# Four expert slots behind each of the last four heads' queries instead of the last two, with the exponentials of two heads one head earlier

## The diff under test

Slots 0 to 3, 4 to 7, 8 to 11 and 12 to 15 now stand behind the queries of heads 4, 5, 6 and 7; before, only slots 0 to 3 and 4 to 7 stood there, behind heads 6 and 7. The softmax exponentials of the first two heads' picks, on ScalarE, move from the steps of heads 4 and 5 to those of heads 3 and 4.

```diff
-EARLY = (6, 7)
+EARLY = (4, 5, 6, 7)
 EARLY_SLOTS = 4
...
                     query(h)
                     score(h - 1)
 
-                    if h in (4, 5):
-                        gates_of(h - 4)
+                    if h in (3, 4):
+                        gates_of(h - 3)
                     if h in EARLY:
                         for q in range(early, early + EARLY_SLOTS // GROUP):
                             weigh(q)
```

## What the kernel has to compute

```python
q = (xc @ w_query).reshape(PEER_CHUNK, PEER_HEADS, 2, half)
s = jnp.einsum('thpk,pnk->thpn', q, sub_keys)
sv, si = lax.top_k(s, PEER_TOPK)
...
top_s, sel = lax.top_k(cand, PEER_TOPK)
eidx = jnp.take_along_axis(cidx, sel, axis=-1)
g = jax.nn.softmax(top_s, axis=-1)
u = expert_down[eidx]
vv = expert_up[eidx]
act = jax.nn.gelu(jnp.einsum('td,thkd->thk', xc, u), approximate=False)
return jnp.einsum('thk,thkd->td', (g * act), vv)
```

## Baseline

| | before |
|---|---|
| time, median of 3 (lowest to highest) | 2968.57 us (2967.52 to 2970.8) |
| profiled execution: time, span | 2964.72 us, 2962.8 us |
| TensorE busy | 2642.4 us, 89% |
| VectorE busy | 1467.9 us, 50% |
| ScalarE busy | 905.2 us, 31% |
| GpSimd busy | 995.4 us, 34% |
| granted TensorE clock, mean | 0.956 |

### One profiled run, no edit

How to read it: one execution, slowest core, us unless ns; L and a number is a source line. 1 busy time by engine, 2 the same in 40 slices (tenths; PEclk the granted TensorE clock), 3 DMA queues, 4 the chain that set the end, 5 groups by cost and what they waited for, 6 DMA issues and landing times.

```text
span 2962.8 us, 29652 instructions
## 1 busy us (share of the span) xinstructions
PE 2642.4 (89%) x9800; PEld 1755.1 (59%) x9800; DVE 1467.9 (50%) x3150; ACT 905.2 (31%) x2248; POOL 995.4 (34%) x1040
## 2 busy tenths in 40 slices
PE   7899888987988888998988889898888999989999
PEld 6467743533434445677545555565355788857888
DVE  1631557798876435323677777777546100172000
ACT  1241134445543222421444444422432200123000
POOL 0000267667677610001576665766700000000000
PEclk9899999999999998999999999999996999979999
DMA  6445699999999964455999999999941344422444
GB/s 253 153 153 188 265 378 410 410 410 409 378 409 410 411 267 151 152 189 191 375 409 411 411 411 410 411 411 412 411 156 41 119 152 156 142 71 86 147 151 156
DMA packets 187296, 817.50 MB, mean 276 GB/s; under 512 B 20592, under 2 KB 22656, under 8 KB 154128
## 3 DMA queue, kind: packets, MB, share of 16 engines
q0 software_dynamic: 148784, 549.31, 46.7%
q1 hardware_dynamic: 38368, 266.35, 24.4%
HBM read 814.54 MB, written 1.05 MB: 275 GB/s over the span
## 4 chain that ended last, share of the span: by engine, by line
PE 52%; DMA 21%; POOL 12%; DVE 6%; issue 6%; ACT 1%; DVEq 0%; SPq 0%; ACTq 0%; POOLq 0%
PE work L603 45%; DMA arena<-experts_down,arena 11%; DMA arena<-experts_up,arena 8%; POOL arena L561 6%; POOL arena L586 6%; PE acc L603 6%; DVE arena L1647 2%; DMA ring<-stream 1%; PE work L677 1%; DVE small L1493 0%; DVE mx L1505 0%; DVE arena L1504 0%; DMA c<-consts 0%; DVE arena L1523 0%; PE acc L677 0%
## 5 line engine op out<-in xcount | busy, mean ns | idle before, releaser
L603 PE MATMUL acc<-arena 128*128 128x512 f32 x1860 | 901.4, 620 | 191.6 <-DMA arena<-experts_up,arena 153.8
L1647 DVE SCALAR_TENSOR_TENSOR arena<-arena,acc 128x1024 f32<-128x1024 f32 x512 | 620.1, 1220 | 370.3 <-DMA arena<-experts_down,arena 356.1
L586 POOL DMA_INDIRECT arena<-experts_down,arena x512 | 494.0, 965 | 909.7 <-DVE arena L1631 661.5
L603 PE MATMUL work<-arena,ring 128*128 128x256 f32 x3460 | 762.9, 383 | 17.6 <-ACT arena L1423 14.5
L603 PEld LDWEIGHTS acc<-arena 128*128 128x128 f32 x1860 | 343.0, 195 | 677.6 <-issue 574.7
L603 PEld LDWEIGHTS work<-arena,ring 128*128 128x128 f32 x3460 | 663.2, 192 | 121.0 <-issue 24.6
L561 POOL DMA_INDIRECT arena<-experts_up,arena x512 | 494.1, 965 | 235.9 <-issue 146.6
L603 PE MATMUL work<-h,ring 128*128 128x256 f32 x1440 | 333.2, 391 | 9.9 <-issue 8.6
L603 PEld LDWEIGHTS work<-h,ring 128*128 128x128 f32 x1440 | 278.0, 196 | 62.8 <-issue 25.0
L1222 ACT ACTIVATE arena<-arena 128x2 f32<-128x2 f32 x256 | 51.9, 203 | 630.5 <-DVE arena L1647 414.8
L603 PE MATMUL work<-lent,ring 128*128 128x256 f32 x992 | 224.2, 379 | 0.0
(11 more groups left out here) (234 smaller groups left out, 1683.7 us busy)
## 6 DMA issues: line engine op xcount, KB each, us to landing
ring<-stream SPq DMA_DIRECT2D x252, 1024.0 KB, 4.9
arena<-experts_down,arena POOLq DMA_INDIRECT x512, 14.9
arena<-experts_up,arena POOLq DMA_INDIRECT x512, 15.0
arena<-na_bias POOLq DMA_DIRECT2D x2, 2048.0 KB, 15.1
arena<-consts POOLq DMA_DIRECT2D x1, 2392.0 KB, 20.9
lent<-consts POOLq DMA_DIRECT2D x2, 1024.0 KB, 16.6
arena<-consts POOLq DMA_DIRECT2D x1, 1816.0 KB, 11.6
x<-x_in SPq DMA_DIRECT2D x1, 1024.0 KB, 5.6
```

What stands on the lines that cost most here:

```text
L586: pool.indirect_dma_start(down[:, (l * PICKS + n) % ROWS, :], None, experts[2 * l], bass.IndirectOffsetOnAxis(ap=expert[:, n:n + 1], axis=0))\
L603: ins = nc.tensor.matmul(o, w, r, start=start, stop=stop, **kw)
L1647: ins = v.scalar_tensor_tensor(row, row, 1.0, tok, ALU.mult, ALU.mult, accum_out=dot[:, n:n + 1])
```

## Forecast, written ahead of the run

The prediction took the gathers (transfers and GpSimd's issue) as the bound, not TensorE. GpSimd going on 10 us later on each layer, with a little given back, made 18 us: 2968.6 + 18 = 2987 us, range 2977 to 2993.

## Measured

New time over old: 1.0068, so slower.

The changed kernel takes 2989.77 us (median of 4, 2988.34 to 2990.48) against 2969.48 us (median of 4 in all, 2967.52 to 2970.8): 20.3 us more, ratio 1.0068, 95% interval 1.0051 to 1.0086. The profiled execution took 2988.34 us, its span is 2986.5 us; busy times moved little (TensorE 2651.4 us, GpSimd 989.0 us).

A forecast was written before the change was run, and what follows sets the result against it.

The forecast's parts named there:

- Its sum: Both layers: a loss of 18 us, 2968.6 + 18 = 2987 us; chance of slower 0.86.
- The pace is set by the gathers: Behind the queries, layer 0: gathers' transfers, GpSimd's issue and the dots hold nearly all the chain, TensorE's matmuls under 6%.
- The main cause: Down row 20, each layer: GpSimd waits for the last head's scores and goes on 10 us later.
- The rival: An experiment's rival: the two added groups cost the queries 17.7 us TensorE never gets back; 2987 to 2991 us, no chance given.
- The earlier gathers: While the queries run: down rows up to 19 and up rows up to 17 go out some 10 us sooner.
- The way to no loss: Gathers limited by transfers, earlier ones count in full, TensorE catches up: near 2966 us; chance within 0.2% was 0.08.
- the cost of a group: In the queries: 8.87 us per group of four slots (1.74 idle, 7.13 matmuls), 17.7 us for two more.
- what is given back: Both layers: transfers already through and layer 1 stretches that TensorE limits may give a little back; no separate size stated.

## Looking back

### Why the prediction was right, and where its terms were off

The prediction said 2987 us in a range of 2977 to 2993; measured are 2989.77. Its sum was a loss of 18 us; the medians differ by 20.3 us.

**The pace is set by the gathers.** It was said that behind the queries the gathers' transfers and GpSimd's issue hold the chain, and not TensorE. This was shown: with the changed kernel's slots left where they are and only GpSimd's wait for the last head's scores moved from down row 20 to down row 26, the kernel took 2966.87 us, ratio 0.9996 (0.9987 to 1.0006) to the kernel before, although TensorE's last scores still ended 19 us later than before. The same move of the wait in the kernel before is worth nothing (2967.37 us, ratio 0.9999, 0.9989 to 1.0008).

**The main cause** is that wait: GpSimd issues the gathers in order, and its loop holds down row 20 until the scores of the last head are done. The two added groups of four slots put off the end of the last scores on layer 0 from 398.30 to 417.44 us. Before, GpSimd came to the wait at 405.9, when the scores were done; now it is through with all that it may issue at 398.4 and stands 19.32 us, on each layer, and in 400 to 420 us the DMA engines move 92 GB/s instead of 406. The gathers go on 11.85 us later than before on layer 0 (417.75 against 405.90), and 11.87 us on layer 1, after the 9.8 us by which that layer begins later. The rival, that the slots' time on TensorE is lost whatever GpSimd does, fell by the run with the wait moved, and again with three groups, behind the queries of the last three heads: there the scores end 7.4 us later, the margin is used up exactly, and the kernel took 2965.68 us, no slower than before (ratio 0.9995, 0.9986 to 1.0005).

**The earlier gathers bring little.** It was said that down rows up to 19 and up rows up to 17 go out sooner and then stop. On layer 0 down row 16 was issued 14.2 us earlier, down row 20 11.8 us later. In bytes the lead is small: from 330 to 400 us the DMA engines moved 360 GB/s instead of 326, or 2.4 MB more (gathers and weights together), and from 400 to 420 us 6.3 MB less. The balance of 3.9 MB is 9.6 us at 406 GB/s (an estimate from these rates); the last gather of layer 0 was 10.1 us late. The way to no loss, that the earlier gathers count in full, did not come about. There was little to win by them: in the kernel before the DMA engines were busy for a share of 0.99 and more from 360 to 388 us, and only from 388 to 398 us did it fall to 0.73. With the wait moved, where the gathers can run on, the kernel was no faster than before.

**Mis-sized: the cost of a group.** The sum took 8.87 us for each added group, 17.7 us in all. The scores were put off by 19.14 us. The first group now cost 3.36 us of idle and 9.96 of matmuls, 13.32 us, where the first group before cost 11.85; the other three kept to 8.87. GpSimd goes on another 0.3 us behind the end of the scores. So the delay of the gathers was 11.9 us on each layer instead of 10.

**Mis-sized as well: what is given back.** The sum took 2 us for it over both layers. Layer 0 gave back 1.8 of its 11.85 us by its last gather (1059.91 against 1049.85). Layer 1 gave back nothing: its last gather is 22.8 us late, 13.0 more than its first. Some of that need not be the wait's: with the wait moved, and with three groups, layer 1 took 2.8 and 2.6 us longer from its first gather to its last than in the kernel before, though these kernels lost no time; why is not shown. The profiled spans differ by 23.7 us, so by the traces the sum is 5.7 us too small, and both terms err to the same side. By the medians it is only 2.3 us too small. The profiled run of the kernel before (2964.72 us) lies below all four that its median is taken from (2967.52 to 2970.8), so part of the closeness may be luck of the runs, and these small terms rest on single traces.

**The exponentials.** That they had no term in the sum was right: with them alone moved the kernel took 2967.87 us (ratio 1.0, 0.999 to 1.0009). The dots began earlier, and GpSimd's wait for the first slot grew from 10.18 to 12.55 us.

### What to carry to other kernels

Work that is pulled ahead of a step delays all that waits for this step, also on engines that the work was to help: before moving it, look up who else is held by the step and how long that margin is. Here it was 7.6 us (398.3 to 405.9); one more group of slots fitted into it at no loss, two overran it and cost about 20 us. A queue that sets the pace is helped only if it can run on and if what it feeds has idle time to fill: here issuing up to 14 us earlier moved 2.4 MB more ahead of a stop that cost 6.3 MB.

### What the runs showed of the hardware

The granted clock of TensorE differed between first groups of the same 16 matmuls (four slots), each behind a short idle time. This is the stretch of the first group of the kernel before (stretch, length, TensorE's busy time, clock, DMA share, GB/s):

```profile
368.00:381.00 13.00, 9.98 (x26) 0.87 1.02 404
```

Of the changed kernel:

```profile
353.00:367.00 14.00, 10.64 (x21) 0.76 1.02 413
```

And with three groups:

```profile
361.00:372.00 11.00, 7.98 (x23) 1.00 1.02 411
```

The idle times ahead were 3.02, 3.36 and 3.02 us, the matmuls took 8.83, 9.96 and 7.13 us. Read in stretches of 2 us, the granted clock of the kernel before was 0.50, the lower level (1.2 GHz), from 373 to 375 us and 1.00, the upper one (2.4 GHz), from 377 us on; that of the changed kernel was 0.50 from 357 to 361 us and 1.00 from 363 us on. With three groups it stayed at 1.00. The Trainium skill ("TensorE: Matmul & The Clock Gate", "Part 1: The HAM clock gate") says that the clock has two levels and that idleness brings it to the lower one; the trace agrees for the first two, while the same 3.02 us of idle left it at the upper level in the third. Layer 1 repeats it: 8.83, 10.17 and 7.13 us behind 3.02, 3.36 and 3.03 us of idle. Why the third kernel differs from the first is not shown. The lower level cost the first group 1.7 us in the kernel before and 2.8 us in the changed kernel, against the 7.13 us of the other groups; that difference of 1.1 us, and 0.3 us of idle more, make up the 1.5 us by which the first group cost more than it did before.

The Trainium skill ("ScalarE activation tables: per-element evaluation and per-set limits", "What a function is on this engine") says that two functions of different sets are one table load of 1283 ns apart. The trace agrees: 1.28 us each. In the changed kernel two of them, for the third head's exponentials and back to the gelu, stand on layer 0 directly behind the last scores (418.10 and 419.72 us), ahead of slot 16.
